# Delta rule's projections and convolution in blocks of 1024 tokens over two PSUM banks

## The edit

The eight PSUM banks are allocated as four pairs. A block is now 1024 tokens: two runs of eight matmuls into the two banks of a pair, then one ScalarE or VectorE instruction over 1024 elements where there were two over 512. Three pairs are used in turn (banks 0-1, 2-3, 6-7) in place of five single banks; bank 4 alone takes all transposes of v, and bank 5 the sums. The sums of squares are issued two blocks later, the transposes two blocks later; the compression's products stand behind the first two blocks as before. The order in which weight groups are loaded is adapted.

```diff
--- before.py
+++ after.py
@@ -243,8 +243,9 @@
     rk, rk2, epsq = (sb(n_, [128, NT, 4], F32) for n_ in ("rk", "rk2", "epsq"))
     eps_ap, one_ap, eps128_ap = cst[:, 0:1], cst[:, 1:2], cst[:, 4:5]
 
-    ps = [es.enter_context(nc.psum_tensor(f"ps{i}", [128, 512], F32)) for i in range(8)]
-    psb = [p[:].bitcast(BF16) for p in ps]
+    ps2 = [es.enter_context(nc.psum_tensor(f"ps{i}", [128, 1024], F32)) for i in range(4)]
+    ps = [ps2[i // 2][:, i % 2 * 512:i % 2 * 512 + 512] for i in range(8)]
+    psb = [p.bitcast(BF16) for p in ps]
 
     def v4(b):
         return ps[b][:].rearrange("p (a b) -> p a b", a=4)
@@ -295,10 +296,10 @@
     PROJ_END = al.at
 
     al = Arena(B0, "g")
-    xbuf = [al(f"xbuf{i}", [128, 515], F32) for i in range(2)]
-    acc = [al(f"acc{i}", [128, 512], F32) for i in range(2)]
-    vtmp = [al(f"vtmp{i}", [128, 512], BF16) for i in range(2)]
-    sqb = [al(f"sqb{i}", [128, 512], BF16) for i in range(2)]
+    xbuf = [al(f"xbuf{i}", [128, 1027], F32) for i in range(2)]
+    acc = [al(f"acc{i}", [128, 1024], F32) for i in range(2)]
+    vtmp = [al(f"vtmp{i}", [128, 1024], BF16) for i in range(2)]
+    sqb = [al(f"sqb{i}", [128, 1024], BF16) for i in range(2)]
     CONV_END = al.at
 
 
@@ -565,12 +566,13 @@
 
 
     GSEQ = []
-    for n_ in range(48):
-        GSEQ.append((n_ // 4, n_ % 4))
+    GPAIR = [0, 1, 3]
+    for n_ in range(24):
+        GSEQ.append((n_ // 2, n_ % 2))
         if n_ % 3 == 2:
-            GSEQ.append((12 + n_ // 12, n_ // 3 % 4))
-    GCG = [cg for g_ in range(4) for cg in (3 * g_, 12 + g_, 3 * g_ + 1, 3 * g_ + 2)]
-    GLAST = [(cg, 3) for cg in GCG]
+            GSEQ.append((12 + n_ // 6, n_ // 3 % 2))
+    GCG = [cg for g_ in range(4) for cg in (3 * g_, 3 * g_ + 1, 12 + g_, 3 * g_ + 2)]
+    GLAST = [(cg, 1) for cg in GCG]
 
     def pool_load_gwb(e, s, w):
         if w >= 4:
@@ -801,93 +803,95 @@
     def pool_gproj(e, s):
         p_pool.wait_ge(e)
         for cg in range(12):
-            for tb in range(4):
-                n = 4 * cg + tb
-                b = tb % 2
+            for tb in range(2):
+                n = 2 * cg + tb
+                b = tb
                 if n >= 2:
                     g_dve.wait_ge(e, ("conv", s, n - 2))
                 if tb == 0:
                     e.memset(xbuf[b][:, 0:3], 0.0).then_inc(*g_pool.up(("halo", s, n)))
                 else:
                     g_act.wait_ge(e, ("copy", s, n - 1))
-                    e.tensor_copy(out=xbuf[b][:, 0:3], in_=xbuf[1 - b][:, 512:515]).then_inc(*g_pool.up(("halo", s, n)))
+                    e.tensor_copy(out=xbuf[b][:, 0:3], in_=xbuf[1 - b][:, 1024:1027]).then_inc(*g_pool.up(("halo", s, n)))
             if cg < 9:
                 pool_load_gwb(e, s, GCG.index(cg) + 4)
             if cg < 9 and cg % 3 == 2:
-                pool_load_gwb(e, s, 4 * (cg // 3) + 5)
+                pool_load_gwb(e, s, 4 * (cg // 3) + 6)
 
     def pe_gproj(e, s):
         def vtok_transposes(n):
             g_act.wait_ge(e, ("silu", s, n))
-            if n >= 34:
-                g_dve.wait_ge(e, ("vtok", s, n - 2))
-            for i4 in range(4):
-                t = e.transpose(psb[6 + n % 2][:, i4 * 128:(i4 + 1) * 128], vtmp[n % 2][:, i4 * 128:(i4 + 1) * 128], ident)
+            if n == 16:
+                p_dve.wait_ge(e, ("vc", s))
+            else:
+                g_dve.wait_ge(e, ("vtok", s, n - 1))
+            for i8 in range(8):
+                t = e.transpose(psb[4][:, i8 * 128:(i8 + 1) * 128], vtmp[n % 2][:, i8 * 128:(i8 + 1) * 128], ident)
             t.then_inc(*g_pe.up(("vT", s, n)))
 
         def sums(n):
             if n == 0:
                 p_dve.wait_ge(e, ("cum", s))
             g_act.wait_ge(e, ("sq", s, n))
-            for i4 in range(4):
-                col = ((n % 4) * 4 + i4) * 8 + n // 4
-                m_ = mm(e, ps[5][:, col:col + 1], sqb[n % 2][:, i4 * 128:(i4 + 1) * 128], ones_bf[:, 0:1], True, True)
+            for i8 in range(8):
+                col = ((n % 2) * 8 + i8) * 8 + n // 2
+                m_ = mm(e, ps[5][:, col:col + 1], sqb[n % 2][:, i8 * 128:(i8 + 1) * 128], ones_bf[:, 0:1], True, True)
             m_.then_inc(*g_pe.up(("sumsq", s, n)))
 
         for p, (cg, tb) in enumerate(GSEQ):
-            n = 4 * cg + tb
+            n = 2 * cg + tb
             w = GCG.index(cg)
             gwb_in[w % 4].wait_ge(e, (s, w))
             if p == 2:
                 pe_compress(e, s)
-            if p == 4:
-                p_dve.wait_ge(e, ("vc", s))
-            if p >= 5:
-                g_act.wait_ge(e, ("x", s) + GSEQ[p - 5])
-            for kc in range(8):
-                m_ = mm(e, ps[p % 5][:], gwb[w % 4][:, kc * 128:(kc + 1) * 128], hT[:, kc, tb * 512:(tb + 1) * 512], kc == 0, kc == 7)
+            if p >= 3:
+                g_act.wait_ge(e, ("x", s) + GSEQ[p - 3])
+            for half in range(2):
+                t0 = tb * 1024 + half * 512
+                for kc in range(8):
+                    m_ = mm(e, ps[2 * GPAIR[p % 3] + half][:], gwb[w % 4][:, kc * 128:(kc + 1) * 128], hT[:, kc, t0:t0 + 512], kc == 0, kc == 7)
             m_.then_inc(*g_pe.up(("p", s, cg, tb)))
-            if 3 <= n < 35:
-                sums(n - 3)
-            if 34 <= n < 48:
+            if 2 <= n < 18:
+                sums(n - 2)
+            if 18 <= n < 24:
                 vtok_transposes(n - 2)
-        vtok_transposes(46)
-        vtok_transposes(47)
+        vtok_transposes(22)
+        vtok_transposes(23)
 
     def act_gproj(e, s):
         def copy_x(n):
             b = n % 2
-            bank = ps[GSEQ.index((n // 4, n % 4)) % 5]
-            g_pe.wait_ge(e, ("p", s, n // 4, n % 4))
+            pair = ps2[GPAIR[GSEQ.index((n // 2, n % 2)) % 3]]
+            g_pe.wait_ge(e, ("p", s, n // 2, n % 2))
             if n >= 2:
                 g_dve.wait_ge(e, ("conv", s, n - 2))
             if n >= 1:
                 g_pool.wait_ge(e, ("halo", s, n - 1))
-            act(e, xbuf[b][:, 3:515], bank[:], AF.Copy).then_inc(*g_act.up(("copy", s, n)))
+            act(e, xbuf[b][:, 3:1027], pair[:], AF.Copy).then_inc(*g_act.up(("copy", s, n)))
             if n >= 2:
                 g_act.wait_ge(e, ("silu", s, n - 2))
-            act(e, acc[b][:], bank[:], AF.Copy, scale=convw[:, n // 4, 3:4]).then_inc(*g_act.up(("x", s, n // 4, n % 4)))
+            act(e, acc[b][:], pair[:], AF.Copy, scale=convw[:, n // 2, 3:4]).then_inc(*g_act.up(("x", s, n // 2, n % 2)))
 
         copy_x(0)
-        for n in range(48):
-            cg, tb, b = n // 4, n % 4, n % 2
-            if n + 1 < 48:
+        for n in range(24):
+            cg, tb, b = n // 2, n % 2, n % 2
+            if n + 1 < 24:
                 copy_x(n + 1)
             g_dve.wait_ge(e, ("conv", s, n))
             if cg < 8:
-                act(e, gq[:, cg, tb * 512:(tb + 1) * 512], acc[b][:], AF.Silu).then_inc(*g_act.up(("silu", s, n)))
+                act(e, gq[:, cg, tb * 1024:(tb + 1) * 1024], acc[b][:], AF.Silu).then_inc(*g_act.up(("silu", s, n)))
                 if n >= 2:
                     g_pe.wait_ge(e, ("sumsq", s, n - 2))
                 g_act.wait_ge(e)
-                act(e, sqb[b][:], gq[:, cg, tb * 512:(tb + 1) * 512], AF.Square).then_inc(*g_act.up(("sq", s, n)))
+                act(e, sqb[b][:], gq[:, cg, tb * 1024:(tb + 1) * 1024], AF.Square).then_inc(*g_act.up(("sq", s, n)))
             else:
-                if n >= 34:
+                if n >= 18:
                     g_pe.wait_ge(e, ("vT", s, n - 2))
                 act(e, vtmp[b][:], acc[b][:], AF.Silu).then_inc(*g_act.up(("silu", s, n)))
             if n % 3 == 2:
-                z = (12 + n // 12, n // 3 % 4)
+                z = (12 + n // 6, n // 3 % 2)
                 g_pe.wait_ge(e, ("p", s) + z)
-                act(e, zT[:, z[0] - 12, z[1] * 512:(z[1] + 1) * 512], ps[GSEQ.index(z) % 5][:], AF.Silu).then_inc(*g_act.up(("x", s) + z))
+                act(e, zT[:, z[0] - 12, z[1] * 1024:(z[1] + 1) * 1024], ps2[GPAIR[GSEQ.index(z) % 3]][:], AF.Silu).then_inc(*g_act.up(("x", s) + z))
         g_dve.wait_ge(e, ("kss", s))
         act(e, rk[:], rk2[:], AF.Ln).then_inc(*g_act.up("ln"))
         g_act.wait_ge(e)
@@ -896,29 +900,29 @@
     def dve_gproj(e, s):
         def vtok_copy(n):
             g_pe.wait_ge(e, ("vT", s, n))
-            e.tensor_copy(out=vtok[:, (n % 4) * 4:(n % 4) * 4 + 4, n // 4 - 8, :],
-                          in_=psb[6 + n % 2][:, 0:512].rearrange("p (a b) -> p a b", a=4)).then_inc(*g_dve.up(("vtok", s, n)))
-
-        for n in range(48):
-            cg, b = n // 4, n % 2
-            g_act.wait_ge(e, ("x", s, cg, n % 4))
+            e.tensor_copy(out=vtok[:, (n % 2) * 8:(n % 2) * 8 + 8, n // 2 - 8, :],
+                          in_=psb[4][:, 0:1024].rearrange("p (a b) -> p a b", a=8)).then_inc(*g_dve.up(("vtok", s, n)))
+
+        for n in range(24):
+            cg, b = n // 2, n % 2
+            g_act.wait_ge(e, ("x", s, cg, n % 2))
```

(12 more changed lines are left out.)

## The computation

```python
SEQ = 2048; D_MODEL = 1024; GDN_HEADS = 4; GDN_HEAD_DIM = 128; GDN_CONV = 4; GDN_WIDTH = 512

def causal_depthwise_conv(x, w):
    return lax.conv_general_dilated(x, w[:, None, :], window_strides=(1,), padding=[(GDN_CONV - 1, 0)],
                                    dimension_numbers=('NWC', 'WIO', 'NWC'), feature_group_count=x.shape[-1])

def gdn_mixer(qkv, z, b, a, conv_w, a_log, dt_bias, norm_g):
    B, T = qkv.shape[0], qkv.shape[1]
    qkv = jax.nn.silu(causal_depthwise_conv(qkv, conv_w)).astype(jnp.float32)
    q, k, v = jnp.split(qkv, 3, axis=-1)
    q = l2norm(q.reshape(B, T, GDN_HEADS, GDN_HEAD_DIM))
    k = l2norm(k.reshape(B, T, GDN_HEADS, GDN_HEAD_DIM))
    v = v.reshape(B, T, GDN_HEADS, GDN_HEAD_DIM)
    beta = jax.nn.sigmoid(b.astype(jnp.float32))
    g = -jnp.exp(a_log.astype(jnp.float32)) * jax.nn.softplus(a.astype(jnp.float32) + dt_bias.astype(jnp.float32))
    o = gated_delta_rule(q, k, v, g, beta)
    o = rmsnorm(o, norm_g) * jax.nn.silu(z.reshape(B, T, GDN_HEADS, GDN_HEAD_DIM).astype(jnp.float32))
    return o.reshape(B, T, GDN_WIDTH).astype(z.dtype)

def hybrid_layer(x, positions, ...):
    h = rmsnorm(x, norm1_g)
    proj = h @ w_in
    nsa_q, nsa_kv, nsa_gate, gdn_qkv, gdn_z, gdn_b, gdn_a = jnp.split(proj, SPLIT_POINTS, axis=-1)
    ...
```

## The kernel as it stood

| what | us |
|---|---|
| time, median of 3 runs | 2480.22 (2477.18 to 2480.6) |
| the profiled execution's own time | 2478.55 |
| its span, slowest core (core 2) | 2477.0 |
| spans of the eight cores | 2460.7 to 2477.0 |
| TensorE busy | 2191.1 (88%) |
| VectorE busy | 1276.7 (52%) |
| ScalarE busy | 1255.5 (51%) |
| GpSimd busy | 651.8 (26%) |

### Profiler output for the unedited kernel

The page is one execution under the profiler, slowest core; times in us unless marked ns, Lnnn a source line. Parts: engine busy times, 40 slices in busy tenths (PEclk is TensorE's granted clock), DMA queues, the critical chain, the costliest instruction groups (busy, mean ns, idle before and its releaser), DMA issues.

```text
span 2477.0 us, 57323 instructions; the slowest of 8 cores (2460.7 to 2477.0 us)
## 1 busy us (share of the span) xinstructions
PE 2191.1 (88%) x20144; PEld 1237.7 (50%) x20340; DVE 1276.7 (52%) x2625; ACT 1255.5 (51%) x2517; POOL 651.8 (26%) x1023
## 2 busy tenths in 40 slices
PE   3889678898978999999979986898888899999997
PEld 2544356666744444444445343676666444444443
DVE  3778668776646212222258786777665631122222
ACT  3778568887943111211157875788878321122111
POOL 1211136555530220011012112465555012101100
PEclk9999889999989999999989998999999899999998
DMA  6411000000046763446341110000000866534422
GB/s 125 125 18 30 6 2 12 7 9 10 7 103 218 130 116 93 107 76 109 104 140 44 26 27 1 7 7 11 7 7 11 246 139 114 97 108 92 75 58 85
DMA packets 65847, 167.80 MB, mean 68 GB/s; under 512 B 8992, under 2 KB 9120, under 8 KB 64800
## 3 DMA queue, kind: packets, MB, share of 16 engines
q0 software_dynamic: 40176, 77.85, 19.5%
q1 hardware_dynamic: 25392, 86.27, 10.7%
HBM read 208.37 MB, written 33.55 MB: 98 GB/s over the span
## 4 chain that ended last, share of the span: by engine, by line
PE 64%; DVE 14%; issue 8%; ACT 7%; DMA 3%; POOL 2%; DVEq 1%; SPq 1%; ACTq 0%; POOLq 0%
PE ps L420 62%; DVE s_gacc L434 5%; DMA s_oxt<-x 2%; ACT s_PT L423 1%; ACT s_gacc L423 1%; DMA s_cbf<-cbf 1%; DVE s_sm L426 1%; ACT s_gxbuf L423 1%; ACT s_gq L423 1%; DVE s_tmpo L426 1%; DVEq L59 1%; DMA s_n_xt<-x 1%; ACT s_gXY L423 1%; PE ps L550 1%; DVE s_selb L431 0%
## 5 line engine op out<-in xcount | busy, mean ns | idle before, releaser
L420 PE MATMUL ps<-s_hT,s_fwgu 128*128 128x512 bf16 x2760 | 609.6, 381 | 7.5 <-DVE s_hT L426 4.5
L423 ACT ACTIVATE s_PT<-ps 128x512 bf16<-128x512 f32 (+1 forms) x928 | 503.7, 590 | 123.6 <-PE ps L420 117.0
L420 PEld LDWEIGHTS ps<-s_hT,s_fwgu 128*128 128x128 bf16 x2816 | 276.3, 98 | 339.9 <-issue 10.5
L420 PE MATMUL ps<-s_QK 96*128 96x512 bf16 (+3 forms) x1088 | 345.5, 342 | 6.7 <-ACT s_PT L423 5.5
L423 ACT ACTIVATE s_fsgt<-ps 128x512 bf16<-128x512 f32 x176 | 105.2, 598 | 484.8 <-PE ps L420 484.7
L420 PE MATMUL ps<-s_Vtok,s_PT 128*128 128x65 bf16 x3296 | 246.9, 196 | 14.0 <-DVE s_onsa L426 5.4
L420 PEld LDWEIGHTS ps<-s_Vtok,s_PT 128*128 128x128 bf16 x3296 | 202.3, 100 | 97.2 <-issue 25.6
L1580 POOL DMA_DIRECT2D s_fwgu<-wg x88 | 47.2, 536 | 762.8 <-PE ps L420 758.6
L434 DVE SCALAR_TENSOR_TENSOR s_gacc<-s_gxbuf,s_convw,s_gacc 128x512 f32<-128x512 f32 x288 | 214.0, 750 | 44.5 <-ACT s_gacc L423 16.2
L426 DVE TENSOR_TENSOR s_factTb<-ps,s_fsgt 128x512 bf16<-128x512 f32 x112 | 77.5, 692 | 309.3 <-PE ps L420 309.3
L420 PE MATMUL ps<-s_hT,s_pwb 128*128 128x512 bf16 x996 | 231.7, 379 | 1.8
(11 more groups left out here) (222 smaller groups left out, 3519.5 us busy)
## 6 DMA issues: line engine op xcount, KB each, us to landing
s_fwgu<-wg POOLq DMA_DIRECT2D x88, 256.0 KB, 4.1
s_fwgu<-wu POOLq DMA_DIRECT2D x88, 256.0 KB, 4.9
s_oxt<-x SPq DMA_DIRECT2D x32, 512.0 KB, 9.6
x2s<-s_ox2t SPq DMA_DIRECT2D x32, 512.0 KB, 6.3
s_fx2t<-x2s SPq DMA_DIRECT2D x32, 512.0 KB, 4.8
out<-s_fx3t SPq DMA_DIRECT2D x32, 512.0 KB, 2.9
s_pxt<-x SPq DMA_DIRECT2D x22, 512.0 KB, 4.9
s_fwd<-wd POOLq DMA_DIRECT2D x44, 256.0 KB, 6.0
```

The costliest lines, as they stand in the source:

```text
L420: return e.matmul(out, lhsT, rhs, start=start, stop=stop, skip_group_check=skip)
L423: return e.activation(out=out, in_=in_, func=func, **kw)
```

## Expected

Three nearly full engines were taken to bound the q and k part, the chain from projection back to TensorE the v part. Start, v part and drain were summed to about 9 us per sequence, 18 for two: 2498 us, range 2480 to 2514.

## Measured

The kernel now needs 0.96% more time.

The changed kernel takes 2502.86 us (2502.75 to 2504.4 over four runs), beside 2480.22 us for the kernel before on the same chip: 1.0096 of it, with a 95% interval of 1.0077 to 1.0116. It is slower by 22.6 us. The forecast was 2498 us in a range of 2480 to 2514.

What follows compares the result with a forecast made beforehand.

Steps and rivals of the forecast that it cites:

- wide instructions: ScalarE and VectorE: a tap takes about 1285 ns per 1024 instead of 750 per 512, a ScalarE pass 1057 instead of 590.
- TensorE saves nothing: Projection matmuls: two PSUM banks still cost 3.4 to 3.6 us, with TensorE over 90% busy in the q and k part.
- coarser steps: Whole stage: waits counted in longer blocks cost more than is saved, about 9 us per sequence, 18 for two.
- the start: Before the first tap: compression's last products come 3.5 us later; with longer first copies about 4.5 us lost per sequence.
- the q and k part: q and k blocks: 2 to 3 us per sequence won at best, eaten by the sums trailing two blocks.
- the v part: v blocks: transposes with one buffer wait for VectorE's copy behind the newer block's taps; 3 to 4 us lost per sequence.
- the drain: End of the stage, after the v blocks: adds 2 to 3 us per sequence.
- the late sums: First sums hold TensorE until a whole block passes taps, silu and square; eats the q and k gain of 2 to 3 us.
- slower step: v blocks: a step over two blocks takes 12 us, 13.3 with z; three blocks about 20 against 17.8 for six old ones.
- The strongest way to the other side: v part: TensorE never waits, saved overheads win 5 us per sequence, the start costs only 3; then about 2472 us.

## Review

### Why the prediction was right, and where it was off

The main cause of the loss of 22.6 us is that TensorE was made to wait in three places where a wait is counted in blocks, and the blocks became twice as long: for the first squares, for the compression's place in its stream, and for VectorE's copy of the transposed v blocks. The delta rule's projections and convolution, the stage that was changed, took 286.7 us for both sequences before (average over the eight cores) and 311.4 after. With those three places moved and the 1024-token blocks kept, it took 273.9 us, and the kernel 2469.1 us instead of 2502.9, less than the 2480 of the kernel before. What no run separates is the time of the waits from that of TensorE's lower clock behind them, and the place of the v copy from the single bank for the transposes: a second bank was not tried.

**The direction and the mechanism were right, the sum less so.** The prediction said that wide instructions save time on ScalarE and VectorE, that TensorE saves nothing and is over 90% busy, and that coarser steps cost more than they bring: 18 us in all, a time of 2498. Measured: 22.6 us, 2502.9; the stage itself grew by 24.7 us over both sequences. Per sequence the prediction's own terms, 4.5 us at the start, nothing in the q and k part, 3 to 4 in the v part and 2 to 3 in the drain, add up to 9.5 to 11.5, not to the 9 that it went on with. Averaged over cores and sequences they measured 4.4, 3.6, 3.5 and 0.9, together 12.4. That the forecast time came so near is in part luck, since the drain was put too high while the q and k part was put at nothing.

**The prices of wide instructions were right.** A tap over 1024 elements was put at 1285 ns and took 1284, 216 ns less than twice the 750 of one over 512. ScalarE's copies took 1.02 and 1.11 us where two narrow ones took twice 0.59 and 0.69. The Trainium skill, "VectorE: DVE Perf Modes", in its section on the TRN2 errata, says that operations reading from SBUF pay a fixed cost per instruction, once for one large tile and each time for small ones; the trace agrees for the taps, with those 216 ns. Reading over the boundary of two PSUM banks cost nothing that shows in the durations of the copies.

**The start was sized well for the first tap.** The compression's products behind two blocks of 1024 were put at 4.5 us per sequence. Counted from VectorE's copy of `cum`, which comes at the same place in both kernels, the first tap came 3.8 us later in the second sequence of core 2 and 5.2 in its first (6.8 and 11.9 us), 4.4 on average. With the products moved behind the first block alone the two stages got 9.7 us shorter together.

**The step that failed is the q and k part behind the start.** The prediction let the late sums only eat the possible gain there, so that the part would cost nothing. It cost 4.0 us in the second sequence of core 2, from the first tap to the last SiLU of k (85.7 us before, 89.7 after), and 3.6 on average. The sums, issued two long blocks behind instead of three short ones, held TensorE for 6.25 us in its first blocks. Its granted clock fell meanwhile, which the prediction had not priced at all. These lines are the changed kernel's TensorE, core 2 (start, us, instruction):

```profile
1378.13 0.35 PE L421 MATMUL ps<-s_cbf,s_gsqb 128*128 128x1 bf16 x8 [6.25 <-ACT s_gsqb L424]
1378.34 9.23 PE L421 MATMUL ps<-s_hT,s_pwb 128*128 128x512 bf16 x32
```

The windows of the same stretch, the changed kernel's first and the kernel before's below (busy us of PE, PEld, DVE, ACT and POOL; the clock is the third number from the end):

```profile
1372.00:1378.00 6.00, 0.00 (x0) 0.00 (x0) 5.69 (x5) 3.50 (x5) 0.11 (x1) 0.83 0.30 45
1378.00:1388.00 10.00, 9.80 (x49) 4.31 (x51) 5.41 (x5) 4.19 (x5) 0.19 (x1) 0.76 0.00 0
```

```profile
1366.00:1372.00 6.00, 4.67 (x24) 1.88 (x23) 5.17 (x8) 4.16 (x8) 1.23 (x3) 1.00 0.00 0
1372.00:1382.00 10.00, 8.36 (x51) 3.83 (x53) 7.97 (x11) 8.59 (x17) 0.81 (x3) 1.00 0.17 27
```

TensorE does nothing from 1372 to 1378, and the mean granted clock of these six microseconds is already 0.83. That of the ten behind them is 0.76, so it spent about half of them at 1.2 GHz and the rest at 2.4. The 32 matmuls took 9.23 us; the same 32 take 7.07 with the clock at 1.00. That is 2.2 us on the path, since ScalarE waits 5.7 us for that block meanwhile. In the kernel before the waits for a square were 1.2 us at most and the clock stayed at 1.00. The Trainium skill, "TensorE: Matmul & The Clock Gate", in "Part 1: The HAM clock gate", puts it so: "the default state is throttled, and activity releases the throttle"; the trace agrees, with 9.23 us after the idle stretch and 7.07 elsewhere. With the sums three blocks behind and nothing else altered, the stages shrank by 13.4 us over both sequences, 11.2 of them between the first tap and the last SiLU of k, where the change had lost 7.3.

**The v part came out as forecast in sum, as two larger terms of opposite sign.** The prediction gave it 3 to 4 us per sequence, from a slower step: three blocks in 20 us against 17.8. Three blocks took 20.2 us (from 1485.9 to 1506.1), and the part as a whole 49.3 us against 46.0, 3.3 more. But the wide instructions won more there than thought, and the waits cost more. With the copy of the transposed block put ahead of the taps and nothing else altered, the v part took 42.0 us against 46.0 in the original kernel: the wide instructions win 4.0 us per sequence, and the copy's place cost 7.3. The step is seen here:

```profile
1493.50 4.06 DVE L435 SCALAR_TENSOR_TENSOR s_gacc<-s_gxbuf,s_convw,s_gacc 128x1024 f32<-128x1024 f32 x3 [2.43 <-ACT s_gacc L424]
...
1497.48 0.68 DVE L903 COPY s_vtok<-ps 128x1024 bf16<-128x1024 bf16 x1
...
1498.31 0.61 PE L829 MATMUL ps<-s_cbf,s_gvtmp 128*128 128x128 bf16 x8 [3.26 <-DVE s_vtok L903]
1499.13 4.92 PE L421 MATMUL ps<-s_hT,s_pwb 128*128 128x512 bf16 x15 [0.21 <-issue]
...
1504.21 1.03 ACT L424 ACTIVATE s_gxbuf<-ps 128x1024 f32<-128x1024 f32 x1 [5.50 <-PE ps L421]
```

Bank 4 is the only one for transposes, so TensorE must wait until VectorE has copied the block before, and VectorE does so only behind three taps of a newer block. TensorE stands for 3.26 us; then a block that takes 3.62 us elsewhere takes 4.92; then ScalarE stands for 5.50 us and VectorE behind it.

**The drain was put too high.** The time from the last SiLU of v to the end of the stage was given 2 to 3 us more per sequence and took 0.9 more.

**The strongest way to the other side** was named as: TensorE never waits in the v part, the wide instructions win 5 us per sequence there, the start costs only 3, and the time is 2472 us. From 2480 these two terms give 2476. The kernel as changed does wait. With all three places moved it nearly does not, and takes 2469.1 us: on core 2, second sequence, the v part takes 41.4 us against 46.0, a gain of 4.6, and the SiLU of the third 1024 tokens comes 2.4 us earlier than in the kernel before, where a cost of 3 had been allowed for. So that way was near to what the wide blocks can do in the v part, but needs edits that the change does not have.

What stays open: moving the sums alone shortened the stages by 13.4 us over both sequences, and the kernel by 8.9. Outside the stage, where the instructions of the two kernels are alike, the slowest core of its profiled execution spent 2194 us and that of the changed kernel's 2188; averaged over the eight cores it is 2186.4 against 2179.6. Of these 6.8 us, 5.5 lie in the mixers and the output projection, between the end of the stage and the first matmul of the feed-forward part. With all three places moved the rest took 2186.5 us as well. What makes it longer there was not found.

### What to carry to other kernels

When a block is made twice as large, look at every dependency that is counted in blocks (an operation issued two or three blocks behind, a product placed after the n-th block, a buffer of which there is one): each of them doubles in time, and must be set anew. Where a stage is bound by TensorE, fewer instructions on the other engines bring nothing by themselves (here 64.2 us against 64.0 in the middle of the q and k part, with all three places moved); they bring something where a chain through those engines sets the pace, as here in the v part (46.0 to 41.4 us). A single wait on TensorE can cost the wait and then part of its clock, here 3.26 us and 1.3 more. Compare the stage between two fixed events of the trace rather than the whole kernel's time, since here the rest of the program differed by up to 18 us from core to core.

### What the runs showed of the hardware

TensorE's granted clock fell around idle times as short as 3 us. Behind 2.79 us of idle time 32 matmuls took 8.75 us instead of 7.07; behind 6.25 us they took 9.23. Behind 3.65 us sixteen took 5.21 instead of 3.61, and behind 3.26 us fifteen took 4.92. In the kernel before, waits of 1.2 us and less in this stage were followed by blocks at the usual rate (eight matmuls in 1.89 us). What TensorE does in the blocks around the wait may count as well; no run here separates the two.
